# Order of the minima, exponentials and reciprocals in the attention stage of a hybrid diffusion step

### What does this kernel compute?

```python
def na_context(h, w_qkv, w_out):            # 256 context tokens
    q, k, v = split_heads(h @ w_qkv)        # 16 heads of 64
    s = einsum('bhqd,bhkd->bhqk', q * HEAD_DIM ** -0.5, k)
    p = softmax(s, axis=-1)
    return merge_heads(einsum('bhqk,bhkd->bhqd', p, v)) @ w_out, k, v

def na_latent(h, k_ctx, v_ctx, w_qkv, rpb, w_out):    # 1024 latent tokens, grid of 16 x 64
    # every query reads a window of 8 x 16 latent keys (from a band of 8 x 32) and 256 cached keys
    s_loc = einsum('bhrjqd,bhrjkd->bhrjqk', qb, kg) + bias
    s_loc = where(valid, s_loc, -inf)
    s_ctx = einsum('bhrjqd,bhkd->bhrjqk', qb, k_ctx)
    p = softmax(concatenate([s_loc, s_ctx], -1), -1)
    o = einsum(p[..., :nk], vg) + einsum(p[..., nk:], v_ctx)
    return merge_heads(o) @ w_out
```

### What was edited?

In a step, VectorE takes the minima of the group's second unit right after those of its first, ahead of out_low of an earlier group and of the first low part. The second reciprocal goes ahead of the context's low part. ScalarE takes the second exponential ahead of the context's high part. No instruction is added or removed, and no semaphore is changed.

```diff
@@ step of ScalarE
                     if turned and local(2 * g):
                         high_local(i, 2 * g + 1)
+                    if scored(g, last):
+                        exps(i, 2 * g + 3)
                     if turned:
                         high_ctx(i, g)
-                    if scored(g, last):
-                        exps(i, 2 * g + 3)
                     if g:
                         out_high(i, g - 1)
@@ step of VectorE
                     if scored(g, last):
                         minima(i, 2 * g + 2)
+                        minima(i, 2 * g + 3)
                     if g >= 2:
                         out_low(i, g - 2)
                     if turned and local(2 * g):
                         low_local(i, 2 * g)
                     if scored(g, last):
-                        minima(i, 2 * g + 3)
                         recip(i, 2 * g + 2)
                     if turned and local(2 * g):
                         low_local(i, 2 * g + 1)
+                    if scored(g, last):
+                        recip(i, 2 * g + 3)
                     if turned:
                         low_ctx(i, g)
-                    if scored(g, last):
-                        recip(i, 2 * g + 3)
                     if g == G:
                         out_low(i, G - 1)
```

### What did one profiled run look like?

The page is one execution under the profiler, slowest core; times in us unless marked ns, Lnnn a source line. Parts: engine busy times, 40 slices in busy tenths (PEclk is TensorE's granted clock), DMA queues, the critical chain, the costliest instruction groups (busy, mean ns, idle before and its releaser), DMA issues. The chain is left out here.

```text
span 3791.9 us, 47285 instructions
## 1 busy us (share of the span) xinstructions
PE 3603.6 (95%) x19244; PEld 3074.2 (81%) x19244; DVE 1523.5 (40%) x2472; ACT 1033.7 (27%) x1552; POOL 1230.1 (32%) x813
## 2 busy tenths in 40 slices
PE   8999998989999999999989998999899999999997
PEld 6788887768788888888868877888778888888885
DVE  2775553664334444344441014777240222111116
ACT  1441111232511111111252224777343111111113
POOL 1531113633422222222361214666253222222223
PEclk9999999999999999999989998999999999999998
DMA  3253323744122222222243456776201111111111
GB/s 118 87 168 119 106 91 132 255 150 156 43 64 70 81 67 73 67 67 67 67 161 128 152 176 164 178 174 158 84 29 39 34 39 39 39 39 34 39 39 61
DMA packets 173366, 365.38 MB, mean 96 GB/s; under 512 B 16839, under 2 KB 98247, under 8 KB 171496
## 3 DMA queue, kind: packets, MB, share of 16 engines
q1 hardware_dynamic: 167720, 352.01, 29.2%
q10 hardware_dynamic: 5440, 10.49, 0.9%
HBM read 284.84 MB, written 77.59 MB: 96 GB/s over the span
## 5 line engine op out<-in xcount | busy, mean ns | idle before, releaser
L148 POOL TENSOR_TENSOR w_lo<-w_raw,w_hi 128x1024 fp32r<-128x1024 f32 x207 | 501.7, 2424 | 1487.1 <-ACT w_hi L142 1487.1
L156 PE MATMUL ps_r<-a_hi,w_hi 128*128 128x512 f32 (+1 forms) x2496 | 643.8, 360 | 17.1 <-POOL a_lo L1796 9.8
L156 PE MATMUL ps_r<-a_lo,w_hi 128*128 128x512 f32 (+1 forms) x2496 | 638.7, 358 | 0.0
L156 PE MATMUL ps_r<-a_hi,w_lo 128*128 128x512 f32 (+1 forms) x2496 | 638.2, 357 | 0.0
L156 PEld LDWEIGHTS ps_r<-a_hi,w_hi 128*128 128x128 f32 x2496 | 417.3, 189 | 100.8 <-POOL a_lo L1796 17.6
L142 ACT ACTIVATE w_hi<-w_raw 128x1024 fp32r<-128x1024 f32 x207 | 217.7, 1052 | 989.7 <-PE ps_r L156 567.0
L156 PEld LDWEIGHTS ps_r<-a_lo,w_hi 128*128 128x128 f32 x2496 | 417.3, 189 | 74.7 <-issue 1.8
L156 PEld LDWEIGHTS ps_r<-a_hi,w_lo 128*128 128x128 f32 x2496 | 416.9, 189 | 74.2
L1989 DVE TENSOR_TENSOR hid_l<-hid_l,ps_r 128x1280 f32<-128x1280 f32 x44 | 65.5, 1488 | 843.6 <-PE ps_r L156 843.6
L2009 DVE SCALAR_TENSOR_TENSOR x_t_l<-ps_r,mod,x_t_l 128x1024 f32<-128x1024 f32 (+1 forms) x288 | 241.4, 880 | 266.0 <-PE ps_r L156 266.0
L1836 POOL TENSOR_TENSOR hid_lo_l<-hid_l,hid_hi_l 128x1280 fp32r<-128x1280 f32 x42 | 134.6, 3205 | 491.3 <-ACT hid_hi_l L1737 491.3
(11 more groups left out here) (249 smaller groups left out, 6060.0 us busy)
## 6 DMA issues: line engine op xcount, KB each, us to landing
w_raw<-in_w_all SPq DMA_DIRECT2D x213, 512.0 KB, 3.6
ada_w_l<-in_ada_t SPq DMA_DIRECT2D x59, 512.0 KB, 3.5
v_hl<-v_d SPq DMA_DIRECT2D x128, 128.0 KB, 2.9
t_tail_f<-in_ada_t SPq DMA_DIRECT2D x24, 512.0 KB, 4.1
spec<-gout_f SPq DMA_DIRECT2D x80, 128.0 KB, 2.1
g_spec_c<-spec ACTq DMA_DIRECT2D x20, 512.0 KB, 4.6
v_d<-z_v_l SPq DMA_DIRECT2D x10, 1024.0 KB, 4.9
q_hl_l<-q_d SPq DMA_DIRECT2D x32, 320.0 KB, 6.7
```

Source lines behind the costliest of these rows:

```text
L148: pool.tensor_tensor(wl[:, s, 0:width], raw[:, s, 0:width], wh[:, s, 0:width].bitcast(F32), ALU.subtract).then_inc(w_split, 1)
L156: last = pe.matmul(out[:, c0:c1], w[:, c % 2, blk * 128:blk * 128 + 128], x[:, c0:c1], start=start and b == 0 and term == 0, stop=stop and ...
```

### How fast was the old version?

| what | value |
|---|---|
| median of 3 runs | 3791.66 us |
| profiled execution: its time, its span | 3793.69 us, 3791.9 us |
| busy over the span: PE, DVE, ACT, POOL | 95%, 40%, 27%, 32% |
| granted clock, mean | 0.978 |
| the mix (line 2251), first and last start | 2315.4 us, 2677.8 us |
| 2400 to 2500 us, busy: PE, DVE, ACT, POOL | 92.09, 75.03, 69.82, 63.20 us |
| the same stretch, granted clock | 1.00 |

### What was predicted before the run?

TensorE was taken to set the pace in the attention stage, with a wait moved onto its path. Delay 67 us, minus 6 for shorter context minima, minus 13 for probability waits, gave 48 us slower: 3840 us, range 3815 to 3862 us.

### Faster or slower?

Change in run time: +0.93%.

| | before | after |
|---|---|---|
| median of the runs taken together | 3789.68 us (4 runs) | 3823.11 us (4 runs, 3818.7 to 3831.18) |
| ratio, 95% interval | | 1.0093 (1.0075 to 1.0111) |
| profiled execution: its time, its span | 3793.69, 3791.9 us | 3818.7, 3816.9 us |
| the mix, first to last start | 2315.4 to 2677.8: 362.4 us | 2304.3 to 2701.7: 397.4 us |
| TensorE, 2290 to 2715 us (the whole stage), waits of the mix for a_lo | 7.6 us, 16 times | 50.2 us, 64 times |

The kernel is 33.4 us slower. The mix is the product with the values on line 2251, and the attention stage grew by 397.4 - 362.4 = 35.0 us.

What follows compares the result with a forecast made beforehand.

Steps and rivals of the forecast that it cites:

- The main cause: Attention stage: the mix waits for out_low, which now stands behind VectorE's second minima; 67 us over 70 steps.
- The chain inside a step: Attention step: from second scores' end, 0.21 us to the minima, 0.75 us for them, then out_low; mix 0.96 us later.
- charging the full delay to steps that could not take it: Attention steps: delay charged to 70 of 80, 67 us, minus 6 us for 16 steps scoring context units.
- The gain set against it: TensorE's 20.4 us of waits for probabilities: earlier reciprocals and longer steps remove most, minus 13 us.
- No cost for the context's later high part: ScalarE's earlier exponential delays this part about a microsecond; its reader, the mix, comes a step later: nothing counted.
- The rival: Attention stage: probability waits are the limit, out_low keeps up, 20.4 us vanish: about 3772 us; faster by over 0.2%: 0.05.

### Why was the prediction right, and which of its terms were off?

The prediction said slower, 3840 us within 3815 to 3862 us; the kernel took 3823.11 us. The direction, the cause and the range held; the size was 33.4 us where 48 us were forecast, because terms of the sum were mis-sized.

**The main cause.** VectorE makes the low copy of the attention output, which frees the single PSUM tile that TensorE's next product with the values (the mix) writes. The change put the minima of the second unit ahead of that copy, and these wait for the second scores. TensorE's waits for the copy rose from 7.6 us to 50.2 us in the stage, which grew from 362.4 to 397.4 us. Moving the minima alone gave the same 50.2 us and 3821.81 us; putting only the copy back ahead of the second minima gave 7.6 us and 3782.21 us. Keeping the changed order but letting the mix wait for the high copy instead (with the low part of the output left out) removed the wait and gave 3783.16 us.

**The chain inside a step was right.** The forecast delay was 0.96 us: 0.21 us from the scores' end to the second minima, 0.75 us for them, then the copy. In a local step of the changed kernel the second minima started 0.21 us after the scores' end, the copy 0.75 us after that, and the mix came 1.52 us after the scores instead of 0.55 us. The schedule repeats every ten steps, once for each of the eight pairs of heads, and four of the ten steps grew by 0.97 to 1.02 us. The copy waited for its place in the list and for nothing else: its input from ScalarE was ready at 2462.82 us, and it started at 2465.03 us, at the end of minima that themselves waited for scores. The Trainium skill says of ScalarE, VectorE and GpSimd, in "PSUM — Partial Sum Buffer", section "Engine vs sequencer instructions", that their queues are strict FIFO; the trace agrees with these two times.

**The step that failed is charging the full delay to steps that could not take it.** The forecast charged it to 70 of the 80 steps (67 us) and took off 6 us for the shorter minima of the 16 steps that score context units: 61 us. The delay itself is read beside the kernel with the copy between the minima, from the start of the mix within each step:

- In the four local steps it was 0.99 to 1.01 us.
- In the two steps that score context units it was 0.56 us, as the sum had it (0.96 - 0.4).
- In the two that transpose a context group it was 0.74 and 0.75 us and not 0.96 us. The second scores are ready there when the first minima end, so the copy is late by the second minima alone.
- In step 6 it was 0.35 us. GpSimd's normalisation holds the transposes there, so the mix already came 1.18 us after the second scores; the copy now makes that 1.53 us.
- Step 1 has no such copy.

That makes 6.95 us a pair, about 56 us. The profile's waits for the copy rose by less, 50.2 - 7.6 = 42.6 us, because a wait is counted only from the modelled end of the matmuls ahead of it: 0.74 us is listed where the mix came 0.99 us later, and nothing in step 6.

**The gain set against it was too small.** The forecast gave back 13 us of waits for probabilities, through earlier reciprocals and longer steps. The waits listed fell by 13.0 us (22.0 to 9.0), which looks like a hit, but the steps show 18 us, in two parts:

- Steps 1 and 6 of a pair, which follow two of the delayed steps, reach their second scores 0.74 and 0.73 us earlier: about 12 us in eight pairs. This comes from the longer steps. With the copy put back between the minima these two steps are as long as before the change, so it is no gain of the order; TensorE spends the time in a different wait.
- The two steps that score context units shrink from 4.12 and 4.20 us to 3.69 and 3.84 us with the copy between the minima: (0.43 + 0.36) x 8 = 6.3 us. This is a gain of the order, and under the full change the later copy hides it: there these steps take 4.26 and 4.40 us.

So 61 - 13 = 48 us was forecast, and 56 - 18 = 38 us is found, close to the 37 us by which the steps of eight pairs grew. Both errors point the same way: the delay was 5 us too large and the gain 5 us too small.

**No cost for the context's later high part** was right. From 2320 to 2700 us VectorE waits 14.9 us for it where it waited 4.8 us, and the exponential and reciprocal moved alone cost nothing measurable (ratio 1.0006, 0.9996 to 1.0016).

**The rival was that nothing is lost** and that the earlier reciprocals remove the 20.4 us of waits for probabilities, so that the time falls to 3772 us. It needed the copy to keep up. It could not, since VectorE takes its list in order and the second scores come late in the step. With the copy put between the minima the rest of the change does bring something: 3782.21 us against 3788.65 us, ratio 0.9977 (0.9968 to 0.9987). The 6.3 us of the steps that score context units are about the whole of that difference.

A second output tile in another PSUM bank might also free the mix from the copy. It wasn't tried: the stage's tiles already take 16 KB a partition. The Trainium skill gives this as all of PSUM ("PSUM — Partial Sum Buffer", section "PSUM: the matmul accumulator"). The other half of the same tile looks free, but the Trainium skill says in "PSUM — Partial Sum Buffer", section "PSUM bank collisions raise a hardware error", that two engines must not access one bank in the same quadrant of partitions at once, whichever bytes they touch; no run here shows it.

### What carries over to other kernels?

On an engine that works in order, place the instruction that frees the bottleneck's buffer ahead of any instruction whose input the bottleneck makes late in the same step; the idle time before such an input is the place for it. Here VectorE was busy for 75 of 100 us in the stage before the change, and one exchange of two neighbours was worth 40.9 us. When such a delay is summed over the steps of a periodic schedule, go through each kind of step of one period with the waits it already has: the delay of 1.0 us was 0.35 us in a step in which another wait already held the mix. Compare the lengths of the steps and not only the listed waits, which left out that 0.35 us.

### What was not expected?

A fall of one wait of TensorE was no sign of a better order. The waits for probabilities went from 22.0 to 9.0 us in a kernel that was 33.4 us slower, and came back to 20.6 us in one with the same order that was faster because its mix did not wait for the low copy.

The code ahead of the attention stage is the same in all the kernels, and yet the first mix started anywhere from 2304.3 to 2315.5 us in their profiled executions. A difference of some microseconds between single spans therefore says little here, while the length of the stage repeated to 0.1 us between the changed kernel and the one with the minima moved alone (397.4 and 397.3 us).
